# Down projection of the 128-wide expert items with the tokens stationary

### What does this kernel compute?

```python
N_EXPERTS, TOP_K, D_MODEL, D_EXPERT = 16, 2, 1024, 1024      # float32 throughout

def grouped_moe(h, router_w, router_b, w_gate, w_up, w_down):
    ...
    flat_e = expert.reshape(-1)
    order = jnp.argsort(flat_e)
    tok = order // TOP_K
    sizes = jnp.bincount(flat_e, length=N_EXPERTS).astype(jnp.int32)
    xs = h[tok]
    a = lax.ragged_dot(xs, w_gate, sizes)
    u = lax.ragged_dot(xs, w_up, sizes)
    y = lax.ragged_dot(jax.nn.silu(a) * u, w_down, sizes)
    y = y * gate.reshape(-1)[order][:, None].astype(y.dtype)
    return jnp.zeros_like(h).at[tok].add(y.astype(h.dtype))
```

### What was edited?

For items with a room of 128, the down projection takes the hidden tokens `aT` as the stationary operand and 512 columns of the down weights as the moving one, so that the result already has a token on each partition. It takes banks 4 and 5 of PSUM, from which VectorE copies straight to `item_y`. These items have no copy by ScalarE and no transpose back. Items with larger rooms stay as they were; the counts waited for are adapted.

```diff
+            by_rows = lambda j: room(j) <= P
+            turned_back = lambda j: sum(0 if by_rows(n) else KD for n in range(j))
+            yrows = lambda j: sum(0 if by_rows(n) else 2 for n in range(j))
...
-                            pe.wait_ge(s_yT, j * 8 + d + 1)
-                            if d % 4 == 0 and (d or not isinstance(j, int) or j):
-
-                                pe.wait_ge(s_yr, j * 2 + d // 4)
+                            pe.wait_ge(s_yT, turned_back(j) + d + 1)
+                            if d == 4:
+
+                                pe.wait_ge(s_yr, j * 2 + 1)
...
                         pe.wait_ge(s_a, j * 8 + 8)
+                        if not isinstance(j, int) or j:
+
+                            pe.wait_ge(s_yr, j * 2)
+                        if by_rows(j):
+                            for h in range(2):
+                                pe.wait_ge(p_in[4 + h], j * 16 + 16)
+                                for f in range(FB):
+                                    m = nc.tensor.matmul(bank(4 + h)[0:C], aT[:, f, 0:C], ring[:, 4 + h, f, :],
+                                                         start=f == 0, stop=f == FB - 1)
+                                m.then_inc(s_y, 4)
+                            return
...
-                        for d in range(KD):
+                        for d in range(0 if by_rows(j) else KD):
                             act.wait_ge(s_y, j * 8 + d + 9)
                             nc.scalar.activation(yT[:, d % 2, 0:C], yb(j, d), ACT.Copy).then_inc(s_yT, 1)
...
-                            dve.wait_ge(s_yt, j * 2 + h + 1)
+                            if by_rows(j):
+                                dve.wait_ge(s_y, j * 8 + 4 * h + 12)
+                            else:
+                                dve.wait_ge(s_yt, yrows(j) + h + 1)
...
-                                m = nc.vector.tensor_copy(yr[0:r1 - r0, b, h * HALF:(h + 1) * HALF], bank(rowb[b])[0:r1 - r0, :])
+                                m = nc.vector.tensor_copy(yr[0:r1 - r0, b, h * HALF:(h + 1) * HALF],
+                                                          bank(4 + h if by_rows(j) else rowb[b])[0:r1 - r0, :])
```

### Where does the old version spend its time?

One profiled execution on the slowest core, in us unless ns is written; L12 is line 12 of the kernel. 1 busy time (PEld: TensorE's weight loads), 2 busy tenths in 40 slices (PEclk: granted clock), 3 DMA queues, 4 the chain that ended last, 5 costly groups with the idle time before them and its releaser, 6 DMA issues. The chain is left out here.

```text
span 4661.0 us, 61468 instructions
## 1 busy us (share of the span) xinstructions
PE 4244.4 (91%) x25164; PEld 3369.6 (72%) x25164; DVE 1412.5 (30%) x2522; ACT 979.4 (21%) x2014; POOL 516.2 (11%) x492
## 2 busy tenths in 40 slices
PE   7799999999967999999975999999989499999994
PEld 2377777777446789999973666666664489999994
DVE  6643333334131101111116444444441311111113
ACT  4433333333000000000112333333331000000102
POOL 0220000000231000000005000000003200000002
PEclk9899999999978999999997999999999699999997
DMA  8770000001135345778852000000010555579894
GB/s 312 247 291 22 22 21 21 21 21 46 37 137 161 128 145 183 240 262 272 294 199 87 14 14 13 13 13 13 13 51 23 186 173 192 196 244 299 296 300 167
DMA packets 468239, 628.09 MB, mean 135 GB/s; under 512 B 30432, under 2 KB 343280, under 8 KB 467928
## 3 DMA queue, kind: packets, MB, share of 16 engines
q1 hardware_dynamic: 439512, 529.33, 34.9%
q0 software_dynamic: 22240, 73.58, 4.4%
q10 hardware_dynamic: 6312, 22.55, 1.2%
HBM read 558.39 MB, written 70.95 MB: 135 GB/s over the span
## 5 line engine op out<-in xcount | busy, mean ns | idle before, releaser
L1507 PE MATMUL ps<-item_xT,expert_ring 128*128 128x128 f32 (+9 forms) x8192 | 1169.6, 306 | 1.1 <-DVE item_xT L1573 1.1
L1507 PEld LDWEIGHTS ps<-item_xT,expert_ring 128*128 128x128 f32 x8192 | 1114.4, 192 | 51.8 <-DVE item_xT L1573 1.4
L1529 PE MATMUL ps<-item_aT,expert_ring 128*128 128x128 f32 (+9 forms) x4096 | 620.2, 307 | 0.0
L1529 PEld LDWEIGHTS ps<-item_aT,expert_ring 128*128 128x128 f32 x4096 | 567.2, 192 | 25.1 <-issue 1.8
L292 PE MATMUL ps<-hT,w_group 128*128 128x512 f32 (+1 forms) x1408 | 532.0, 537 | 6.0 <-ACT df_probs L1092 3.9
L292 PEld LDWEIGHTS ps<-hT,w_group 128*128 128x128 f32 x1408 | 265.7, 191 | 255.1 <-issue 242.7
L1580 DVE TENSOR_TENSOR item_aT<-item_silu,ps 128x128 f32<-128x128 f32 (+9 forms) x256 | 83.8, 327 | 1069.7 <-ACT item_silu L1550 1069.7
L1550 ACT ACTIVATE item_silu<-ps 128x128 f32<-128x128 f32 (+9 forms) x256 | 79.1, 309 | 1137.0 <-PE ps L1507 1137.0
L400 PE MATMUL ps<-hT,oT 128*128 128x512 f32 x576 | 253.9, 601 | 15.9 <-DMA router_w<-in_router_w 15.9
L973 PE MATMUL ps<-df_kT,df_qT 64*128 64x512 f32 (+1 forms) x768 | 257.5, 535 | 0.0
L1588 DVE COPY item_y<-ps 128x512 f32<-128x512 f32 (+3 forms) x106 | 69.0, 684 | 599.9 <-PE ps L1520 599.9
(11 more groups left out here) (196 smaller groups left out, 4198.9 us busy)
## 6 DMA issues: line engine op xcount, KB each, us to landing
expert_ring<-in_expert_w_gate SPq DMA_DIRECT2D x128, 1024.0 KB, 5.3
expert_ring<-in_expert_w_up SPq DMA_DIRECT2D x128, 1024.0 KB, 8.3
expert_ring<-in_expert_w_down SPq DMA_DIRECT2D x64, 2048.0 KB
mod_ring<-in_mod_w SPq DMA_DIRECT2D x24, 2048.0 KB, 10.4
slot_out<-rows POOLq DMA_DIRECT2D x7, 4096.0 KB, 46.8
w_group<-in_w_qkv SPq DMA_DIRECT2D x48, 512.0 KB, 5.3
slot_out<-item_y ACTq DMA_DIRECT2D x35, 512.0 KB, 7.7
h_rows<-hr SPq DMA_DIRECT2D x18, 512.0 KB, 2.6
```

What stands on the lines that cost most here:

```text
L1507: m = nc.tensor.matmul(gub(j, b, w), ring[:, b // 2, k, w * 256 + (b % 2) * P:w * 256 + (b % 2 + 1) * P], xT[:, k, 0:C], start=k == 0, sto ...
L1529: m = nc.tensor.matmul(yb(j, d), ring[:, 4 + d // 4, f, (d % 4) * P:(d % 4 + 1) * P], aT[:, f, 0:C], start=f == 0, stop=f == FB - 1)
```

### How long did it take before?

| what | value |
|---|---|
| median of 3 runs | 4670.02 us (4668.69 to 4672.05) |
| the profiled execution's own time, its span | 4662.88 us, 4661.0 us |
| TensorE (PE) busy | 4244.4 us, 91% of the span |
| VectorE (DVE), ScalarE (ACT) busy | 1412.5 us (30%), 979.4 us (21%) |
| DMA, mean over the span | 135 GB/s |
| matmuls of gate and up, of down, all rooms (lines 1507, 1529) | 1169.6 us, 620.2 us |
| mean granted TensorE clock | 0.956 of full |

### What happened to the run time?

New time over old: 0.9934, so faster.

| what | before | after |
|---|---|---|
| median (range), runs | 4669.35 us (4665.55 to 4672.05), 4 | 4636.6 us (4635.24 to 4639.03), 4 |
| the profiled execution's own time, its span | 4662.88, 4661.0 us | 4636.77, 4634.9 us |
| TensorE busy | 4244.4 us, 91% | 4221.6 us, 91% |
| ScalarE, VectorE busy | 979.4, 1412.5 us | 949.1, 1412.5 us |
| mean granted TensorE clock | 0.956 | 0.956 |

The ratio of the times is 0.9934 with a 95% interval of 0.9919 to 0.995: faster by 0.5 to 0.8%.

The account below looks back on a forecast made before the run. TensorE was taken to bound the expert stages; about 1.7 us saved an item, 14 times, gives 24 us and a forecast of 4646 us, range 4638 to 4656.

Parts of the forecast that it names:

- What bounds the kernel: Expert stages, stretches of 128-wide items: TensorE busy 98.3 us of 100 at full clock; whatever leaves its stream leaves the time.
- How many items: 128-wide items over both layers: 3584 gate and up records at 256 an item, so 14 items touched.
- The cost before: Down projection of one 128-wide item: 15.64 us, with 64 matmuls, eight transposes back and a 0.26 us wait for ScalarE's copy.
- The cost after: Down projection of one 128-wide item: 16 matmuls with 512 columns moving, 32 records at 433 to 438 ns, 13.9 to 14.0 us.
- What goes: Same down projection: small cost of many short records, transposes and last wait go, saving about 1.7 us an item, 24 us.
- The DMA as the limit: Weight ring in 128-wide items: DMA share rises from 0.91 to about 0.95, 311 GB/s; expected to hold, perhaps a little given back.
- The rival: Heads of 128-wide items: late pieces stop TensorE, its clock falls; 1 us lost net per item, about 4684 us; slower: 0.02.

Follow-up runs that it names:

- the second comparison: The changed kernel again, no edit, beside before on one chip: 4637.88 us against 4663.88 us of before, ratio 0.9947.

### Why was the prediction nearly right, and where it fell short?

The main cause of the outcome: TensorE sets the pace of the expert stages, and the change takes 1.91 us out of its stream in each of 14 items, 26.7 us, which the spans of the two traces show as 26.1 us. The 1.91 us have three parts. The first two were measured by putting them back, one on top of the other; the third is what is left:

| part | us an item | shown by |
|---|---|---|
| 16 matmuls of 512 columns instead of 64 of 128 | 0.55 | with each 512-column matmul cut into four of 128, a down projection took 14.29 us against 13.74 |
| the eight transposes back | 0.87 | with 128-column matmuls and eight transposes among them it took 15.16 us against 14.29 |
| the handover at the end, with the wait for ScalarE's last copy | 0.48 | before took 15.64 us against 15.16 |

The last part was not put back by itself. The trace of before agrees with it: there the last transpose starts 0.42 us later than it would in an unbroken stream, with ScalarE's copy as what it waited for, and the next gate 0.06 us later. Exchanging which operand is stationary, at 128 columns, changed nothing (14.29 us both ways).

- **What bounds the kernel.** The prediction said TensorE, and that whatever leaves its stream leaves the time. That held. With ScalarE's copies alone put back the down projection was 13.73 us as without them, and the kernel took 0.9945 of the time of before, against 0.9947 without them.
- **How many items.** The prediction counted 14, from 3584 records at 256 an item. The 448 new records at 32 an item confirm it.
- **The cost before.** 15.64 us for a down projection, read from the timeline, was right.
- **The cost after: the term that was mis-sized.** The prediction gave 13.9 to 14.0 us for the 32 records and measured was 13.73 us, a pace of 429 ns. It had taken 433 and 438 ns from the 512-column matmuls of another stage. The 433 was that group's mean duration, 596 ns, less 163 ns of overlap with the next record; the mean holds some slow records, while the new ones last 592 ns at the median, which by the same subtraction gives 429. And busy time over count, 438 ns, counts in the overlap that every block's last record leaves at its end (here 13.90 us of busy time for 13.73 us from start to start). So the saving was put at 1.7 us an item instead of 1.91, 24 us instead of 26.7.
- **What goes.** The prediction named the small cost of each short record, the transposes and the last wait. These are the parts in the table. A 128-column record took 14.29 / 128 = 111.6 ns and a 512-column one 13.73 / 32 = 429 ns. Four of the short ones are thus 17.5 ns longer than one of the long ones, for the same columns.
- The Trainium skill, "TensorE: Matmul & The Clock Gate", section "Back-to-back issue gap", gives 134 cycles for 128 columns and 518 for 512 at 2.4 GHz as the gap of a matmul taken by itself. A float32 matmul leaves two records here. If such a matmul takes four passes (the Trainium skill, "FP8 and Floating Point Precision", section "TensorE Precision Notes", has true float32 in four), a record is two, and an estimate from that table is 111.7 and 431.7 ns a record. The traces agree, with 111.6 and 429 ns. For a stream of weight loads and matmuls the same section gives about 81 and 131 ns a matmul instead, an estimate of 162 and 262 ns a record; the traces do not agree with that.
- **The DMA as the limit.** The prediction had its share rise to 0.95, at 311 GB/s, and expected the weights to come in time all the same, with perhaps a little given back. The share came out at 0.93 to 0.94 and the rate at 308 to 314 GB/s, and nothing was given back: TensorE's matmuls on the weight ring never waited for a piece. With three quarters of the down projection left out, TensorE alone would have taken 33.8 us an item, and in the one run of this the weights held items to 37.2 to 39.3 us, at 364 GB/s. So the share of 0.93 stood for more headroom than it seemed, 44.1 against 37 to 39 us.
- **The rival**, late pieces and a falling clock with 4684 us, did not happen: the granted clock of the stretches after is 1.00. Its mechanism exists: with three quarters of the down projection left out, TensorE stopped 2.12 us for a piece and the granted clock was then 0.57 for 4 us.
- **The range.** Both measurements, 4636.6 and 4637.88 us, lie just below the low end of 4638 to 4656 us. Of the 9 us between the predicted 4646 and the first, about 3 are the mis-sized term. The rest lies in no item, and its cause stays open beyond the scatter of the runs: in the second comparison, before itself took 4663.88 us against the 4670.02 that the prediction started from, and the gain was 26.0 us.

### What carries over to other kernels?

Where TensorE runs without a break, a change of layout is worth what it takes out of TensorE's own stream, not what it saves on the engines around it: here, for each item, 0.87 us for eight transposes, 0.48 us for a handover at the end, 0.55 us for short matmuls, and nothing for the 30 us of ScalarE in all. Put the operand with fewer columns where it is stationary if that lets 512 columns of the other move. For the pace of a kind of matmul take starts in a timeline, first of this block to first of the next, not a group's busy time over its count, which adds the overlap at each block's end.

### What did the runs show of the hardware?

- With 128x128 stationary operands in float32, exchanging the stationary and the moving operand (weights from the ring against tokens) left the down projection at 14.29 us both ways.
- The DMA carried 367 GB/s for 100 us on this core, more than any stretch of before that was read (336). That was with three quarters of the down projection left out. In that run its share shows as 1.07 and 1.08, so a share near 1 is no ceiling to plan with.
- The time of one kernel scatters more than its items do. With 128-column matmuls and the transposes put back, the profiled span was 4663.1 us, where the median of the runs was 4658.03; its first item of 128 came 5.2 us later than in the changed kernel (transposes ahead of its down projection at 2225.66 against 2220.46 us), though the work up to there is the same. Of these, 3.1 us were there when the first gathered rows of layer 0 were transposed (1425.0 against 1421.9 us), ahead of all items. What decides that was not looked for.
